# The first layer's projection, convolution, attention and output projection in one block of 56 weight slabs

## The edit

The stages named above are replaced by one block, `mixing_stage`, of 14 tiles or 56 slabs. A slab of the first eight tiles holds 256 columns of one part and the 256 columns 1024 further on (a with gate, q with k), loaded by two transfers. Gating, turning, taps, norm and heads are put at fixed slabs on each engine. The heads' probabilities are normalised before they are turned, are written into the biases' buffer, and the values are weighed for four heads at a time after slabs 38 to 41, straight into the turned form that `w_out` needs. The first eight slabs of `w_out` alternate between two tiles, so that the halves of the rows that come from the convolution go first. `gated_stage`, `conv_norm_stage`, `turn_stage`, `attention_stage` and `branch_stage` are deleted. The diff, cut to its core:

```diff
@@ class Core, load_slab and split_high
         src = dma(i)
+        if isinstance(src, tuple):
+            for n in range(2):
+                sp.dma_start(self.ring[:, i, :, n * T:(n + 1) * T], src[n]).then_inc(self.landed[i], 16)
+            return
         sp.dma_start(self.ring[:, i, :, 0:src.shape[-1]], src).then_inc(self.landed[i], 16)
 
     def split_high(self, act, tile, i, w=512):
-        act.wait_ge(self.landed[i], tile * 16 + 16)
+        act.wait_ge(self.landed[i], tile * 16 + (self.paired * 16 + 16))
         act.wait_ge(self.slabs_used, tile * RING + (i + 1))
...
+IN_TILES, MIX_TILES, PAIR_TILES = 10, 14, 8
+IN_SLABS, MIX_SLABS = IN_TILES * RING, MIX_TILES * RING
+TAPS_FROM, TAPS_EACH = 8, 10
+
+
+def mixing_slab(s):
+
+    if s < IN_SLABS:
+        return s // RING, s % RING
+    j = s - IN_SLABS
+    if j < 8:
+        return IN_TILES + j // 2 % 2, 2 * (j // 4) + j % 2
+    return IN_TILES + j // RING, j % RING
+
+
+def last_mixing_slab(t):
+
+    return max(s for s in range(MIX_SLABS) if mixing_slab(s)[0] == t)
+
+
+def mixing_source(w_in, w_out, s):
+
+    t, r = mixing_slab(s)
+    if t < PAIR_TILES:
+        at = (0 if t < 4 else 2 * CW) + t % 4 * T
+        return tile_view(w_in, at, T)(r), tile_view(w_in, at + CW, T)(r)
+    if t < IN_TILES:
+        return tile_view(w_in, 4 * CW + (t - 8) * 512)(r)
+    return tile_view(w_out, (t - IN_TILES) * 512)(r)
+
+
+def mixing_stage(core, block, w_in, w_out, rpb, gain_row, nexts, b):
...
+    work = [(c, k) for c0 in range(0, CC, 2) for k in range(TAPS) for c in (c0, c0 + 1)]
+    taps_slabs = -(-len(work) // TAPS_EACH)
+    laid_at = [TAPS_FROM + (2 * TAPS * (p + 1) - 1) // TAPS_EACH for p in range(CC // 2)]
...
+    @block.sync
+    def _(sp):
...
+        for s in range(RING, MIX_SLABS):
+            core.load_slab(sp, lambda i: mixing_source(w_in, w_out, s), base + s // RING, s % RING)
+            if s < 2 * RING:
+                some_biases(ROWS + 2 * (s - RING), 2)
+            elif s < 3 * RING:
+                some_biases(2 * ROWS + s - RING, 1)
+            if s == IN_SLABS + RING:
+                sp.wait_ge(silu, 2)
+                sp.dma_start(b.gains[:], gain_row.partition_broadcast(P)).then_inc(gains_in, 16)
+        for i in range(RING):
+            core.load_slab(sp, nexts, base + MIX_TILES, i)
...
+    @block.tensor
+    def _(pe):
...
+        def score(h):
+            at = h % 2 * HD
+            pe.wait_ge(qk_laid, h // 2 + 1)
+            pe.wait_ge(masked, h)
+            for half in range(NH):
+                last = mm(core.ps[:, 5, half * T:(half + 1) * T], b.qk[at:at + HD, h // 2, 0, half * P:(half + 1) * P],
+                          b.qk[at:at + HD, h // 2, 1, :], start=True, stop=True)
+            last.then_inc(scored, 1)
+
+        def turn_probs(h):
+            pe.wait_ge(evened, h + 1)
+            pe.wait_ge(probs_laid, h)
+            for k in range(NH):
+                for half in range(NH):
+                    last = turn(core.ps[:, 6, k * T + half * P:k * T + (half + 1) * P],
+                                b.s[:, h % 2, half, k * P:(k + 1) * P], core.ident)
+            last.then_inc(probs_turned, 1)
+
+        def weigh_values(g):
+            pe.wait_ge(*evacuated(8 + g // 2))
+            pe.wait_ge(probs_laid, 4 * g + 4)
+            if g == 0:
+                pe.wait_ge(masked, HEADS)
+            elif g == 1:
+                pe.wait_ge(qk_laid, HEADS // 2)
+            elif g == 2:
+                pe.wait_ge(probs_laid, HEADS)
+            else:
+                pe.wait_ge(var_in, 1)
+            for h in range(4 * g, 4 * g + 4):
+                at, c = h % 2 * HD, h // 2 % 2
+                for k in range(NH):
+                    last = mm(core.ps[at:at + HD, MIX_BANKS[g], c * T:(c + 1) * T], b.v[:, k, h * HD:(h + 1) * HD],
+                              b.bias[:, h, k, :], start=k == 0, stop=k == NH - 1)
+            last.then_inc(mixed, 1)
...
+        for s in range(MIX_SLABS):
+            t, r = mixing_slab(s)
+            if r == 0:
+                pe.wait_ge(core.outs_free, (t + outs) * 2 + 2)
+            if t >= IN_TILES:
+                pe.wait_ge(*((c_low, r + 1) if r < 2 else (a_low, 2 * (r - 1))))
+            core.multiply_slab(pe, base + s // RING, s % RING, 2 * (t % 2), core.th, core.tl, 4 * r, r == 0, r == RING - 1)
+            if s in (5, 9, 13, 17):
+                turn_gated(s // RING - 1)
+            if 23 <= s < 23 + HEADS:
+                turn_probs(s - 23)
+            if 21 <= s < 21 + HEADS:
+                score(s - 21)
+            if 20 <= s < 36 and s % RING < 2:
+                turn_heads(2 * (s // RING - 5) + s % RING)
+            if s in laid_at:
+                sum_conv(laid_at.index(s))
+            if s == laid_at[-1] + 2:
+                sum_squares()
+            if 38 <= s < 42:
+                weigh_values(s - 38)
+    @block.scalar
+    def _(act):
...
+        def lay_probs(h):
+            act.wait_ge(probs_turned, h + 1)
+            nc.scalar.copy(b.bias[:, h, :, :], core.ps[:, 6, :].rearrange("p (k t) -> p k t", k=2)).then_inc(probs_laid, 1)
+
+        def exponents(h):
+            act.wait_ge(peaked, h + 1)
+            for half in range(NH):
+                nc.scalar.activation(b.s[:, h % 2, half, :], b.s[:, h % 2, half, :], ACT.Exp,
+                                     bias=b.peak[:, h % 2, half:half + 1],
+                                     accum_out=b.total[:, h, half:half + 1]).then_inc(exps, 1)
...
+        for s in range(MIX_SLABS):
+            core.paired = min(s // RING + 1, PAIR_TILES)
+            if s >= split:
+                core.split_high(act, base + s // RING, s % RING)
+            if s % RING == 0 and 0 < s <= IN_SLABS:
+                read_out(s // RING - 1)
+            if s in (7, 11, 15, 19):
+                lay_gated(s // RING - 1)
+            if 22 <= s < 38 and s % RING in (2, 3):
+                lay_heads(2 * (s // RING - 5) + s % RING - 2)
+            if 25 <= s < 25 + HEADS:
+                lay_probs(s - 25)
+            if s == laid_at[-1] + 2:
+                squares_of_conv()
+            if s == laid_at[-1] + 4:
+                act.wait_ge(var_in, 1)
+                nc.scalar.activation(ROOT, VAR, ACT.Sqrt).then_inc(rooted, 1)
+            if 23 <= s < 23 + HEADS:
+                exponents(s - 23)
+            if s == laid_at[-1] + 5:
+                sigmoids()
+            if s in (38, 39):
+                conv_high(s - 38)
+            if s == 41:
+                attended_high(0)
+            if 41 <= s < 44:
+                attended_high(s - 40)
+            if s in (47, 49, 53):
+                sums({47: 10, 49: 11, 53: 12}[s])
+        core.split_high(act, base + MIX_TILES, 0)
+        nc.scalar.activation(core.small[:, 60:61], core.ident[:, 0:1], ACT.Sqrt)
+        sums(MIX_TILES - 1)
+    @block.vector
+    def _(dve):
...
+        def mask_and_peak(h):
+            dve.wait_ge(scored, h + 1)
+            if h == 0:
+                dve.wait_ge(biases_masked, HEADS)
+            if h >= 2:
+                dve.wait_ge(probs_turned, h - 1)
+            m = head_biases(h)
+            o = b.s[:, h % 2].rearrange("p a (r k) -> p (a r) k", k=GRID_W)
+            i = core.ps[:, 5, :].rearrange("p (r k) -> p r k", k=GRID_W)
+            nc.vector.scalar_tensor_tensor(out=o, in0=i, scalar=scale, in1=m, op0=ALU.mult, op1=ALU.add).then_inc(masked, 1)
+            dve.wait_ge(masked, h + 1)
+            nc.vector.tensor_reduce(b.peak[:, h % 2, :], b.s[:, h % 2], AX.X, ALU.max, negate=True).then_inc(peaked, 1)
+
+        def even(h):
+            dve.wait_ge(exps, 2 * h + 2)
+            nc.vector.reciprocal(b.inverse[:, h, :], b.total[:, h, :]).then_inc(inverted, 1)
+            dve.wait_ge(inverted, h + 1)
+            tt(b.s[:, h % 2], b.s[:, h % 2], b.inverse[:, h, :].unsqueeze(2).broadcast_to([P, NH, T]),
+               ALU.mult).then_inc(evened, 1)
...
+        for s in range(MIX_SLABS):
+            if s >= split:
+                core.split_low(dve, base + s // RING, s % RING)
+            if s in (5, 9, 13, 17):
+                gate(s // RING - 1)
+            if s == laid_at[-1] + 4:
+                variance()
+            if 24 <= s < 24 + HEADS:
+                even(s - 24)
+            if 23 <= s < 23 + HEADS:
+                mask_and_peak(s - 23)
+            if TAPS_FROM <= s < TAPS_FROM + taps_slabs:
+                some_taps((s - TAPS_FROM) * TAPS_EACH, min((s - TAPS_FROM + 1) * TAPS_EACH, len(work)))
+            if s == laid_at[-1] + 2:
+                centre()
+            if s == laid_at[-1] + 4:
+                deviation()
+            if s == laid_at[-1] + 5:
+                norm()
+                scale_conv()
+            if s == 38:
+                swish()
+            if s == 39:
+                conv_low(0)
+                conv_low(1)
+            if s == 41:
+                attended_low(0)
+            if 41 <= s < 44:
```

(171 more changed lines are left out.)

313 lines of the change are left out of this document (198 added, 115 removed).

## What the kernel has to compute

```python
h = rms_norm(x, pre_mix_g)
proj = h @ w_in                          # 2048 x 5120
a, gate, q, k, v = split(proj)           # 1024 columns each
yc = conformer_conv_group(a, gate, w_dw, b_dw, conv_ln_g, conv_ln_b)
     # a * sigmoid(gate), 31 taps along the tokens for each channel, bias, layer norm, silu
ya = neighbourhood_attention_group(q, k, v, rpb)
     # 16 heads of 64: softmax(q k^T / 8 + relative biases, masked to a window) v
mix = concatenate([yc, ya]) @ w_out      # 2048 x 2048
x = x + rms_norm(mix, post_mix_g)
```

## Baseline

| what | value |
|---|---|
| time, median of 3 runs | 3233.36 us (3233.05 to 3233.89) |
| span of the profiled execution | 3233.2 us |
| TensorE matmul busy | 2442.6 us (76%) |
| VectorE busy | 2188.2 us (68%) |
| ScalarE busy | 1107.1 us (34%) |
| GpSimd busy | 823.7 us (25%) |
| first slab's multiplication starts | 35.91 us |
| last scaling of the w_out result | 491.58 us |

### Profiler output for the unedited kernel

The page is one execution under the profiler, slowest core; times in us unless marked ns, Lnnn a source line. Parts: engine busy times, 40 slices in busy tenths (PEclk is TensorE's granted clock), DMA queues, the critical chain, the costliest instruction groups (busy, mean ns, idle before and its releaser), DMA issues. The chain is left out here.

```text
span 3233.2 us, 30451 instructions
## 1 busy us (share of the span) xinstructions
PE 2442.6 (76%) x10473; PEld 1867.0 (58%) x10473; DVE 2188.2 (68%) x3036; ACT 1107.1 (34%) x1880; POOL 823.7 (25%) x571
## 2 busy tenths in 40 slices
PE   6896999999999999999999996000034005999994
PEld 5765787888888887888778796000023004444441
DVE  3698546545454555564545558999999999565668
ACT  4434235344343445454555442000089105000000
POOL 0200000000010100000000002777766773644444
PEclk9998599999999999999999998555555558999997
DMA  8452065565656555655435564999999996999998
GB/s 241 156 169 91 7 203 176 189 195 183 193 184 194 181 195 173 201 172 176 153 122 183 175 213 185 420 397 386 393 394 394 389 404 217 376 409 410 409 409 344
DMA packets 277587, 813.19 MB, mean 252 GB/s; under 512 B 32601, under 2 KB 40001, under 8 KB 243424
## 3 DMA queue, kind: packets, MB, share of 16 engines
q1 hardware_dynamic: 203504, 408.87, 37.9%
q0 software_dynamic: 73728, 402.69, 31.4%
q10 hardware_dynamic: 240, 0.18, 0.0%
HBM read 807.48 MB, written 4.19 MB: 251 GB/s over the span
## 5 line engine op out<-in xcount | busy, mean ns | idle before, releaser
L194 DVE TENSOR_TENSOR wl<-ring,wh 128x1024 fp32r<-128x1024 f32 (+2 forms) x616 | 738.9, 1241 | 647.1 <-ACT wh L189 644.5
L189 ACT CAST wh<-ring 128x1024 fp32r<-128x1024 f32 (+2 forms) x616 | 609.7, 1040 | 702.7 <-PE ps L210 649.1
L208 PE MATMUL ps<-wh,th 128*128 128x512 f32 (+1 forms) x1632 | 641.5, 393 | 28.8 <-DVE wl L194 21.6
L1805 POOL DMA_INDIRECT expert_rows<-in_peer_u,index x256 | 481.7, 1882 | 626.7 <-PE ps L1891 437.8
L210 PE MATMUL ps<-wh,tl 128*128 128x512 f32 (+1 forms) x1632 | 634.4, 389 | 0.0
L209 PE MATMUL ps<-wl,th 128*128 128x512 f32 (+1 forms) x1632 | 634.3, 389 | 0.0
L2195 DVE CUSTOM_DVE_ANT_0 junk<-expert_rows,h 128x2048 f32<-128x2048 f32 x256 | 570.1, 2287 | 6.0 <-DMA expert_rows<-in_peer_u,index 5.1
L2218 DVE SCALAR_TENSOR_TENSOR x_and_pieces<-expert_pieces,const,x_and_pieces 128x1024 f32<-128x1024 f32 x256 | 327.8, 1283 | 170.1 <-DMA expert_pieces<-in_peer_v,piece_index 87.2
L2278 PE MATMUL ps<-expert_slabs,by_expert 128*128 128x512 f32 x1024 | 439.7, 592 | 0.7 <-ACT by_expert L2319 0.7
L208 PEld LDWEIGHTS ps<-wh,th 128*128 128x128 f32 x1632 | 308.0, 189 | 101.8 <-DVE wl L194 31.8
L210 PEld LDWEIGHTS ps<-wh,tl 128*128 128x128 f32 x1632 | 307.7, 189 | 63.6
(11 more groups left out here) (332 smaller groups left out, 2748.5 us busy)
## 6 DMA issues: line engine op xcount, KB each, us to landing
ring<-in_w_in SPq DMA_DIRECT2D x112, 1024.0 KB, 5.1
ring<-in_w_up SPq DMA_DIRECT2D x64, 1024.0 KB, 5.3
ring<-in_w_down SPq DMA_DIRECT2D x64, 1024.0 KB, 5.0
expert_slabs<-in_peer_v SPq DMA_DIRECT2D x128, 512.0 KB, 6.8
ring<-in_w_out SPq DMA_DIRECT2D x32, 1024.0 KB, 5.0
ring<-in_w_peer_q SPq DMA_DIRECT2D x16, 1024.0 KB, 5.2
ring<-in_w_ukv SPq DMA_DIRECT2D x8, 1024.0 KB, 5.3
ring<-in_w_uq SPq DMA_DIRECT2D x8, 768.0 KB, 4.6
```

Source lines behind the costliest of these rows:

```text
L189: self.nc.scalar.copy(self.wh[:, i % 2, two, 0:w], self.ring[:, i, two, 0:w]).then_inc(self.high_ready, 1)
L194: self.nc.vector.tensor_tensor(self.wl[:, i % 2, two, 0:w], self.ring[:, i, two, 0:w], self.wh[:, i % 2, two, 0:w].bitcast(F32), ALU.subtr ...
L208: mm(o, hi, wh, start=start and k == 0, stop=False)
L1805: nc.gpsimd.indirect_dma_start(p.rows[:, n % GR, :], None, peer_u, bass.IndirectOffsetOnAxis(ap=p.index[:, n:n + 1], axis=0)).then_inc(p.l ...
```

## Forecast, written ahead of the run

Limits in turn: VectorE in qkv, a stretch without slabs, TensorE in w_out. Slab times by the slower engine sum to 396 us against 458; gain 62 less 6 for waits, 56 us, gives 3177 us, range 3152 to 3203.

## Timing with the edit

New time over old: 0.9832, so faster.

| what | time |
|---|---|
| before, median of 4 runs | 3233.20 us (3233.02 to 3233.89) |
| after, median of 4 runs | 3179.53 us (3179.01 to 3184.04) |
| ratio | 0.9832, 95% interval 0.9820 to 0.9844 |

A forecast was written before the change was run, and what follows sets the result against it.

The forecast's parts named there:

- the 109 us without slabs: 296 to 405 us, no weight slab multiplied: 24 us of norm and turning, 85 us of heads; the change removes the stretch.
- 0 to 7, from 34 us: First eight slabs of the changed block: TensorE is the slower engine, 49 us with the slow start.
- Slabs 8 to 22: Slabs with split and ten taps on VectorE: 6.4 us each, 98 us with the gates.
- Slabs 23 to 32: Slabs with split, taps and a head: 2.4 + 4.0 + 2.3 us plus handovers, 8.9 us each, 89 us.
- Slabs 33 to 38: Slabs with scores, turning and the norm: 8.2 us each, 49 us.
- Slabs 39 to 44: Slabs at 5.5 us plus weighing of values, 50 us; weighing taken as shaped like the scores, 15 us at full clock.
- 45 to 55: Last slabs of the changed block: 61 us together.
- The 458 us: Time of the part where the change acts, about 34 to 492 us, in the kernel before; set against 396 us.
- The 6 us: Taken off the 62 us gain for waits between engines that now pass through the slab order, leaving 56 us.
- The feared side: Heads' chains VectorE-ScalarE-TensorE hold next splits: slabs 23 to 43 take 13 us, not 8.7; costs 90 us, 3268 us; slower 0.04.

## Afterwards

### Why the prediction was right, and where its terms were off

**Main cause.** Before, no weight slab was multiplied from 286 to 402 us, while the convolution was normed, q and k were turned and the heads were computed. In the heads TensorE set the pace, at the lower of its two clocks: 40.00 of 40 us busy at granted clock 0.50 (1.2 GHz, where 1.00 is 2.4 GHz). In the changed kernel this work stands between slabs that go on all the time, and the granted clock is 0.92 to 1.00 in the mean of each of six stretches. With only the heads taken back out of the slabs, in their new form, the kernel took 3200.1 us: 20.6 of the 53.7 us were gone. Those heads ran at granted clock 0.53, and no run had them outside the slabs at 1.00, so how much of the 20.6 us is the clock and how much the place stays open. With the convolution's norm taken out as well it took 3206.0 us, 26.5 us more than the changed kernel; the 5 to 6 us between the two are of the size of the runs' spread.

The other 27 to 28 us no run took apart; the traces tell where most of them lie. Around the stretch without slabs, from one slab's split to the next, 116.8 us passed before and 79.6 us in the kernel with norm and heads taken out, 37 us less. Of these, 20 us are sixteen rounds of heads at 3.38 us instead of 4.64, since the new form weighs the values outside the rounds; another 11 us are the turning of q and k (6.1 us of TensorE) and the stage that split the heads' result (5.0 us until the next slab), both of which this kernel has between slabs. The pause of 11 us at the gated stage is gone too. Against this stand the slower taps (15 us), the weighing of the values, now 8.0 us behind slabs 38 to 41, and a start 2.7 us later.

**Which way the time goes.** The prediction said that the 109 us without slabs go, that their work costs less in the slabs, and that the kernel comes to 3177 us. It came to 3179.5 us. The direction and the mechanism held. The stretch was longer than 109 us: 115.8 us from the start of the last operation on a slab to that of the next. The sum did not use this number. That the sum agreed so closely was luck: two of its terms were too low, by 22 us together, and the four others too high, by 18 us. From one of VectorE's splits to another, by the trace of the changed kernel:

| slabs | predicted | measured |
|---|---|---|
| 0 to 7, from 34 us | 49 | 46.7 |
| 8 to 22 | 98 | 110.3 |
| 23 to 32 | 89 | 82.4 |
| 33 to 38 | 49 | 58.9 |
| 39 to 44 | 50 | 41.5 |
| 45 to 55 | 61 | 59.9 |
| behind them, to the last scaling of the `w_out` result | none | 5.7 |
| together | 396 | 405.4 |

The 458 us that the prediction set against its 396 run up to that last scaling, so its sum lacked a term of 5.7 us there. The 6 us that it took off the gain as a reserve for waits between engines happened to be as much.

**Slabs 8 to 22, mis-sized by 12 us.** The prediction gave each slab its split and ten taps (steps of the convolution) of 0.40 us, a mean measured in a stretch where GpSimd was idle. In the changed kernel GpSimd adds the window mask to the biases just there, and taps that ran beside it took up to 10.22 us for ten, not 4.04. With the mask added to one column only, these slabs took 95.4 us and the kernel 3165.0 us, 14.5 us less than the changed kernel. Before, the same masking lay over slabs 8 to 15, where it stretched most of VectorE's splits (3.5 us for two instead of 2.4) in time that VectorE had to spare: a slab still passed every 5.4 us in the mean; the change moved it beside an engine that sets the pace. The Trainium skill, page "SBUF — State Buffer", section "Who interferes with whom", states that a VectorE instruction with two inputs in SBUF contends with a GpSimd instruction that reads SBUF; the trace agrees, as both the taps and the masking got longer (a masking up to 6.04 us, where the median is 1.48).

**Slabs 23 to 32, mis-sized by 7 us the other way.** Split, taps and 2.3 us for one head, with the handovers between engines, were to be 8.9 us a slab; 8.35 us were measured in most of them, of which the head has 2.1. The handovers cost next to nothing: VectorE was busy for 81.24 of these 82.40 us.

**Slabs 33 to 38, mis-sized by 10 us.** The prediction added busy times of the norm and took 8.2 us for a slab. It left out the order on ScalarE. There the copy of a finished tile of v out of PSUM waits 8.2 us for TensorE, and behind it come the root and eight sigmoids of the norm, with four table loads of 1.28 us in this stretch, all ahead of later splits and exponents. The step from slab 36 to 37 took 16.1 us. With that copy moved behind the exponents it took 9.5 us, the next step 13.1 instead of 12.0 us, and the part ended 5.3 us earlier.

**Slabs 39 to 44, mis-sized by 8 us the other way.** The prediction gave the weighing of the values the cost of the scores, as having "the same shape". It cost less than half: the weighing's 64 records in the trace took 8.0 us, the scores' 64 took 18.8 us. Single records are of nearly the same length (388 and 417 ns in the mean), but the weighing's lie over one another more.

**The clock.** The prediction halved the scores' 29.9 us for the full clock, to 15; 18.8 us were measured, and in the kernel before four of these operations took 2.07 us at granted clock 0.50 and 1.13 at 1.00, more than half. The prediction named the clock of 0.54 and did not say that it set the serial heads' pace. In the kernel before, six extra wide operations in each round lifted it from 0.50 to 1.00, shortened the round from 4.64 to 3.92 us and the kernel by 10.2 us. The Trainium skill, page "TensorE: Matmul & The Clock Gate", section "What's actually happening", says that "the default state is throttled, and activity releases the throttle". The trace agrees as to the direction: 0.50 without the extra operations, 1.00 with them. But TensorE was recorded as busy for the whole stretch in both, so its busy share alone does not tell the clock; there the measurement decides.

**The feared side.** The way to end slower was that every head's chain between the three engines holds the next split, 13 us a slab over slabs 23 to 43. It did not come about where taps gave the chain time (8.35 us a slab). Two steps around the norm were about as long, 16.1 and 12.0 us, but in the main for another reason: ahead of those splits stood the 8.2 us of waiting for the copy of v and the sigmoids, beside a wait of 3.3 us for a head's maximum.

### What to carry to other kernels

A serial stage between two streams of matrix work costs its whole length, and, where TensorE's small operations set its pace, at half the clock; putting it between the slabs pays. But about half of the gain here was still there with norm and heads outside the slabs: it came from the shorter form of the heads' work and from the smaller stages that stayed between slabs, and no run parts these two. A mean duration holds only beside the same neighbours: before work is moved beside a busy engine, see what GpSimd will be doing there. When work is placed by slab number, add up not only busy times but, on each in-order engine, what stands behind each wait, above all ahead of the next slab's split.

### What was not expected of the hardware

TensorE was recorded as busy for 40.00 of 40 us of turning, scores and weighing at granted clock 0.50; with six more operations of 512 columns per round the clock was 1.00, and the same work took 2.42 us instead of 4.64 (the round of 3.92 us less 1.50 for the six, by the starts). A VectorE operation of 0.47 us took 1.09 us in the mean over ten while GpSimd added tensors in SBUF, and a GpSimd operation with a median of 1.48 us took up to 6.04 us. Weighing the values, 64 output partitions and 256 columns in 64 records, took 8.0 us, less than half of the scores' 18.8 us for 64 records of 256 columns over 64 input partitions, though a single record took 388 ns against 417. The transfers of the first eight half slabs also took SyncE 10.2 us to issue where four whole ones took 3.9 us, and the first slab came 2.7 us later (VectorE's first split starts at 37.32 instead of 34.63 us): the stage behind them began at 20.5 us, when the issuing had ended at 20.06 us, and before at 17.8 us, when it had ended at 14.13 us.
